# A weight stream in packets of 4 KB instead of whole rows of up to 16 KB

## The diff under test

The transfer of each ring slot is issued with an upper limit of 4,096 bytes for one contiguous piece. A row of 16 KB becomes four pieces in the same order, and a row of 4 KB stays whole. Addresses, sizes and order of the transfers, and the waits around them, stay as they are.

```diff
 UNIT = 4096
 SLOTS = 8
 FLIGHT = 3
+PIECE = 4096
...
                 if n >= SLOTS:
                     sp.wait_ge(multiplied, n - SLOTS + 1)
-                sp.dma_start(ring[:, n % SLOTS, 0:size], src).then_inc(unit_loaded[n % SLOTS], 16)
+                sp.dma_start(ring[:, n % SLOTS, 0:size], src, max_dma_last_dim=PIECE).then_inc(unit_loaded[n % SLOTS], 16)
```

## The computation

```python
h = rmsnorm(x, norm_mix_pre)
c_a, c_g, z, xbc, dt_raw = split(h @ w_in)
u = silu(layernorm(causal_conv31(c_a * sigmoid(c_g))))
xs, bm, cm = split(silu(causal_conv4(xbc)))
y = gated_rmsnorm(ssd_chunked(xs, softplus(dt_raw), a_head, bm, cm) + D * xs, z)
x = x + rmsnorm(concat([u, y]) @ w_out, norm_mix_post)
h = rmsnorm(x, norm_ffn_pre)
x = x + rmsnorm((silu(h @ w_gate) * (h @ w_up)) @ w_down, norm_ffn_post)
```

## Where the time went without the edit

| what | before |
|---|---|
| time, median of 3 runs | 611.24 us (603.09 to 612.78) |
| the profiled execution: its time | 604.12 us |
| the profiled execution: span of the slowest core | 602.3 us |
| busy: TensorE matmul, VectorE, ScalarE | 385.2, 63.7, 54.5 us |
| moved by DMA | 200.49 MB, mean 333 GB/s |
| spans of the 8 cores | 597.7 to 602.3 us |

### One profiled run, no edit

How to read it: one execution, slowest core, us unless ns; L and a number is a source line. 1 busy time by engine, 2 the same in 40 slices (tenths; PEclk the granted TensorE clock), 3 DMA queues, 4 the chain that set the end, 5 groups by cost and what they waited for, 6 DMA issues and landing times.

```text
span 602.3 us, 5638 instructions; the slowest of 8 cores (597.7 to 602.3 us)
## 1 busy us (share of the span) xinstructions
PE 385.2 (64%) x2541; PEld 171.7 (29%) x2541; DVE 63.7 (11%) x117; ACT 54.5 (9%) x107; POOL 5.5 (1%) x26
## 2 busy tenths in 40 slices
PE   2899999999974655646464645544543645544554
PEld 2757658587721101001010101010110312211222
DVE  1341011476301000000000000000000000000001
ACT  4142011221411100000000000000000100000000
POOL 3000000000000000000000000000000000000000
PEclk9999999999986656565677575787576765767768
DMA  8999999999999999999999999999999999999984
GB/s 267 336 346 334 348 341 347 344 331 337 339 344 342 338 344 345 341 337 342 347 343 342 341 344 342 339 332 337 335 339 341 342 344 342 330 346 336 335 293 163
DMA packets 15583, 200.49 MB, mean 333 GB/s; under 512 B 1732, under 2 KB 2244, under 8 KB 2632
## 3 DMA queue, kind: packets, MB, share of 16 engines
q1 hardware_dynamic: 15120, 199.50, 97.3%
q10 hardware_dynamic: 440, 0.64, 0.4%
HBM read 199.87 MB, written 0.26 MB: 332 GB/s over the span
## 4 chain that ended last, share of the span: by engine, by line
DMA 99%; SPq 0%; PE 0%; issue 0%; ACT 0%; DVE 0%; DVEq 0%
DMA ring<-in_w_ffn 46%; DMA ring<-in_w_down 21%; DMA ring<-in_w_glu 13%; DMA ring<-in_w_out 6%; DMA ring<-in_w_blocks 3%; DMA ring<-in_w_z 3%; DMA ring<-in_w_c 3%; DMA ring<-in_w_last 2%; DMA ring<-in_w_end 1%; SPq L282 0%; PE ps L888 0%; PE ps L897 0%; SPq L290 0%; ACT sq_work L451 0%; DVE h_row L698 0%
## 5 line engine op out<-in xcount | busy, mean ns | idle before, releaser
L946 PE MATMUL ps<-ring,h_t 128*32 128x512 f32 (+1 forms) x768 | 140.9, 876 | 122.4 <-DMA ring<-in_w_ffn 121.6
L888 PE MATMUL ps<-ring,hid_t 128*32 128x256 f32 x704 | 70.3, 566 | 63.6 <-DMA ring<-in_w_down 59.9
L946 PEld LDWEIGHTS ps<-ring,h_t 128*32 128x32 f32 x768 | 26.3, 143 | 234.9 <-DMA ring<-in_w_ffn 183.2
L770 PE MATMUL ps<-x_t,ring 128*128 128x256 f32 x384 | 84.8, 380 | 0.0
L770 PEld LDWEIGHTS ps<-x_t,ring 128*128 128x128 f32 x384 | 72.4, 190 | 12.0 <-issue 2.5
L888 PEld LDWEIGHTS ps<-ring,hid_t 128*32 128x32 f32 x704 | 29.4, 153 | 104.5 <-DMA ring<-in_w_down 56.8
L685 DVE TENSOR_TENSOR hidden<-ps,silu_gate 128x512 f32<-128x512 f32 (+1 forms) x3 | 1.9, 647 | 263.0 <-PE ps L946 263.0
L748 PE MATMUL ps<-ring,x_t 128*64 128x512 f32 x128 | 28.3, 595 | 0.0
L479 ACT ACTIVATE silu_gate<-ps 128x512 f32<-128x512 f32 (+1 forms) x3 | 1.7, 563 | 239.0 <-PE ps L946 239.0
L888 PE MATMUL ps<-ring,y_t 128*32 128x512 f32 x64 | 11.6, 866 | 8.5 <-DMA ring<-in_w_out 8.0
L576 DVE SCALAR_TENSOR_TENSOR xs_t<-x_pad,par,xs_t 128x256 f32<-128x256 f32 x24 | 11.6, 485 | 47.7 <-ACT x_pad L382 47.1
(11 more groups left out here) (149 smaller groups left out, 139.4 us busy)
## 6 DMA issues: line engine op xcount, KB each, us to landing
ring<-in_w_ffn SPq DMA_DIRECT2D x32, 2048.0 KB, 18.5
ring<-in_w_down SPq DMA_DIRECT2D x20, 2048.0 KB, 18.7
ring<-in_w_ffn SPq DMA_DIRECT2D x16, 1536.0 KB, 14.1
ring<-in_w_glu SPq DMA_DIRECT2D x8, 2048.0 KB, 19.0
ring<-in_w_out SPq DMA_DIRECT2D x8, 2048.0 KB, 18.7
ring<-in_w_blocks SPq DMA_DIRECT2D x6, 2048.0 KB, 18.7
ring<-in_w_z SPq DMA_DIRECT2D x4, 2048.0 KB, 18.7
ring<-in_w_c SPq DMA_DIRECT2D x2, 2048.0 KB, 19.1
```

What stands on the lines that cost most here:

```text
L770: last = pe.matmul(ps[:, block_bank(m), 0:WIN], w[:, b, k, :], x_t[:, k, :], start=(k == 0), stop=(k == KC - 1))
L888: last = pe.matmul(tile(bank, j)[:, 0:width], chunk, w[:, i, j, b, :], start=(first and i == 0), stop=(final and i == len(chunks) - 1))
L946: last = pe.matmul(tile(pass_banks(i)[g], j)[:, 0:width], h_t[:, k, :], w[:, q, g, j, :], start=(k == 0), stop=(k == KC - 1))
```

## Timing with the edit

Change in run time: +2.8%.

| | before | after |
|---|---|---|
| time, median of 4 runs each | 607.16 us (602.32 to 612.78) | 619.25 us (618.56 to 620.01) |
| ratio, 95% interval | | 1.0284 [1.0256, 1.0311] |
| the profiled execution: span of the slowest core | 602.3 us | 617.4 us |
| moved by DMA, mean | 333 GB/s | 325 GB/s |

The kernel became slower by 2.84%. The page of the kernel after: the queues (packets, MB, share of the 16 engines' span), and the chain that ended last, by engine.

What follows compares the result with a forecast made beforehand. The prediction took the weight stream to bound the kernel from end to end. With nothing removed and 0 to 10 us added, mostly hidden behind the memory, it forecast 612 us, in a range of 600 to 640 us.

Steps and rivals of the forecast that it cites:

- transfers bound the kernel from end to end: Whole kernel: 99% of the chain of waits is transfers into the ring; the change adds packets, about 12,900 becoming about 48,100.
- issuing stays off the path: Issuing queue: 328 ns per transfer against 5.3 us of waiting per landing; even an issue of 1.3 us would fit.
- The step that failed: Weight stream: memory behind the engines, rather than packets, sets 340 GB/s, so most added time hides behind the memory.
- the sum of 0 to 10 us: Whole kernel: nothing removed, 0 to 10 us added, most of it hidden behind the memory.
- The 177 ns for a 4 KB packet: Last two transfers: 252 GB/s at busy share 0.68, read as 371 GB/s at full share, or 177 ns a packet.
- the 193 ns: Time for 4 KB at the long rows' 341 GB/s, compared with 177 ns to claim small packets can be served faster.
- The way in which it was to end slower: Stream: a fixed cost per packet, read from 16 KB and 12 KB rows; part held possible, whole unlikely; slower had chance 0.32.
- 27 ns and 674 us: Fixed cost per packet and resulting kernel time if that cost held whole: the stream's 590 us would grow by 63 us.
- within 2%: Forecast outcome for the whole kernel's time, given chance 0.58, against 0.10 for faster and 0.32 for slower.

## Afterwards

### Why the prediction was wrong

The main cause of the 2.84%: every packet costs its DMA engine about 9 ns on top of its bytes, and the stream, which is the chain of waits from end to end, pays that for 35,200 more packets, 2,200 on each of the 16 engines. With the change on eight cores the stream took 24.6 ns longer for each 16 KB on an engine, 8.2 ns for each of the three added packets; 2,200 times 8.2 ns is 18 us. Measured were about 17 us by the ratio, which puts the kernel before at 602 us and the kernel after at 619.25, and 15.1 us between the spans of the two profiled executions. That the price does not come from sharing the memory was shown on one core alone, where nobody else asks for memory: whole rows took 500.2 us, packets of 4 KB 514.89 us, and an engine's time for 16 KB rose from 611 to 639 ns, 9.4 ns a packet. It grows with the count: pieces of 2 KB on eight cores took 7.05% longer than whole rows, and a feed-forward stretch shows 10.5 ns for each of the seven added packets.

The traces also record each packet, and there the price can be read without a rate. For the packets that start between 215 and 375 us, over all eight cores:

| pieces of | most frequent duration of a packet | that, for all pieces of 16 KB | the mean, for all pieces of 16 KB | difference |
|---|---|---|---|---|
| 16 KB | 611 ns | 611 ns | 764 ns | 153 ns |
| 8 KB | 309 ns | 618 ns | 774 ns | 156 ns |
| 4 KB | 159 ns | 636 ns | 790 ns | 154 ns |
| 2 KB | 84 ns | 672 ns | 840 ns | 168 ns |

The most frequent durations are about 75 ns for each 2 KB plus about 9 ns for the packet. For 16 KB it is 611 ns on one core, on two and on eight. What sharing adds is waiting on a part of the packets (53% of the 16 KB rows took over 5% longer than 611 ns, 18% of the 4 KB packets over 5% longer than 159); it comes to 153 ns for 16 KB with whole rows and 154 with 4 KB packets, so the price stands on top of it.

Point by point:

- That transfers bound the kernel from end to end, and that the change adds packets and no bytes, was right: 98% of the chain after are transfers, and the queue carries the same 199.50 MB in 50,320 packets instead of 15,120.
- That issuing stays off the path was right: 368 ns instead of 328, with 5.3 us of waiting for each of the 48 feed-forward transfers.
- The step that failed: "I take the 340 GB/s to be set by the memory behind the engines rather than by packets", so that most of the added time "hides behind the memory". Its first half holds: one core alone streamed 428 GB/s, two neighbours 344 each, eight cores 343. The second half does not follow from it. With two neighbours held to 344 GB/s, 4 KB packets brought them to 332 and 333, 8.8 ns a packet, nearly the 9.4 ns of one core alone. Here the limit that cores share and the price of each packet added up on engines that are occupied all the time; the larger did not swallow the smaller. So the sum of 0 to 10 us, "of which most hides", was too small: 15 to 17 us came.
- The evidence for that step was a comparison of unlike moments. The 177 ns for a 4 KB packet came from the last transfers, where the engines were busy 0.68 of the time (and where 39 rows of 8 KB still ran beside the 256 packets of 4 KB), the 193 ns (192 at 341 GB/s) from the full stream with its waiting. On one core alone 4 KB took 160 ns as a packet of its own and 153 ns as a quarter of a long row: the price was inside the 177 ns. It even stood in the trace of the kernel before: 243 of those 256 packets took 159 ns, and the most frequent 16 KB row 611 ns, so four such packets take 25 ns longer than one row.
- The way in which it was to end slower, a fixed time for each packet, was the mechanism; its size was off. From 341 GB/s with 16 KB rows and 337 with 12 KB rows on one core it came out at 27 ns and 674 us; measured were 8.2 to 10.5 ns and 619.25 us. Half a GB/s of rounding in the two rates moves that figure by about 7 ns, and the cores differ by more. Taken over all eight cores of the kernel before, in longer stretches, the rates are 342.8 (215 to 375 us) and 341.5 GB/s (405 to 450 us), 764.8 and 575.7 ns a row, which leaves 8 ns: the right size, but partly by luck, since single cores lie between 338 and 345 with 12 KB rows and 1 GB/s there moves the result by 7 ns.
- So 612 us as the likeliest time was 7 us short, and "within 2%" the wrong side of the line; the time lay in the range of 600 to 640. That 612 came so near owes something to luck: the prediction counted from 611.24 us, the median of three runs, while the ratio puts the kernel before at 602; from there the same sum gives about 603, 16 us short.

What the Trainium skill says fits in part. The Trainium skill's "HBM Reference", in its Specifications, has the two cores of a pair share a memory of about 716 GB/s, about 358 each, and a core alone at about 425; the runs agree on the kind, with 344 each and 428. In the Trainium skill "DMA: Bandwidth & Descriptors", under "Why small descriptors are slow (HBM only)", states a fixed overhead of about 3 cycles for each packet, at 32 bytes a cycle, as the first of two mechanisms; by that one alone, an estimate from that page, 16 KB in four packets would take 524 cycles instead of 515, 1.7% more. The measurement decides: 4.6% on one core (639 against 611 ns), 3.2% on eight (789.4 against 764.8 ns).

What stays open: what on a packet's way from memory through its engine takes the 9 ns, and why the waiting for the shared memory stays near 150 ns for 16 KB when each packet takes longer by itself. The runs show that the two add, not why.

### What to carry to other kernels

Where a stream of weights keeps the DMA engines at a share of 1.00, count packets and multiply: here about 9 ns for each packet of an engine, whoever else shares the memory, so contiguous pieces (here up to 16 KB) are best left as long as the layout has them. A resource that is the limit on average does not make another cost free; here it was hidden only where the DMA engines had idle time, as in the front part on one core, where TensorE set the pace and the cost of 4 KB packets shrank to 0.7 us. To find the price before a change, compare the most frequent durations of single packets of two sizes in the trace of the kernel before (here 611 ns for 16 KB, 159 ns for 4 KB); rates are coarse, as 1 GB/s moved the price worked out from them by 7 ns.

### What the runs showed of the hardware that was not expected

- The rate under sharing is the same for two cores as for eight: 344 and 343 GB/s each. One core alone had 428, so a core on its own is a poor stand-in for the rate, though a fair one for the price of a packet.
- A packet of 4 bytes took 9 ns: 1,713 of the 1,733 on the slowest core of the kernel before. That is about the price found for a packet of any size, though the runs don't show that the two are the same thing.
- Issuing a transfer did not grow in proportion to its packets: 328 ns with whole rows, 368 ns with pieces of 8 KB and of 4 KB. With pieces of 2 KB the median was 1,829 ns and the longest feed-forward issue 3,642 ns, with the DMA share still full.
- In the profile with pieces of 8 KB the granted clock of TensorE in the front (50 to 180 us) was 0.81 on two of the eight cores, where TensorE was busy without a gap, and 0.99 or 1.00 on the other six; the kernel before had 1.00 on all eight (50 to 170 us). On the slowest core, one of the two, the chain went through TensorE for 28% of the span, and the kernel before took 616.15 us in that series against 607.16 in the first.
